# Three of eight weight chunks by another queue, as float32, with the cast on ScalarE and VectorE

## The edit

Chunks 0 to 4 of w_ada stay with Pool's casting queue. Chunks 5 to 7 are loaded as float32 (1 MB each) by SP's queue, between the x tiles of group 0, into the space of sections 4 to 6 of Win. VectorE casts the first 1024 columns of each to bfloat16 and ScalarE the other 1024. PE waits for both casts in place of the DMA. Pool issues sections 4 to 6 of w_in when the casts are done; sections 2 and 3 keep their place.

```diff
@@ -138,6 +138,7 @@
     GR6, SHR = (EEF[0:6, 1024 * i:1024 * i + 1024].rearrange("p (j c) -> p j c", j=2) for i in range(2))
     NGR = SG[0:6, 2:4, :]
     WA = [flat(X[:]).bitcast(BF16)[:, 2048 * k:2048 * k + 2048] for k in range(4)] + [flat(WOG[:])[:, 2048 * k:2048 * k + 2048] for k in range(4)]
+    WAF = {k: Win[:, k - 1, :, :].rearrange("p k c -> p (k c)").bitcast(F32) for k in (5, 6, 7)}
     SCB = IB[:, 1:3, :].rearrange("p a (k m) -> p (a k) m", m=128)
     ONEF = flat(QD[:]).bitcast(F32)[0:1, 0:128]
     MODC = flat(Q[:])[0:6, 0:2048]
@@ -365,7 +366,11 @@
             take(pe, ("mod", c), s_modc, (3, 4, 1, 2)[c])
         pe.wait_ge(s_sc.sem, 3)
         for k in range(8):
-            pe.wait_ge(d_wa[k].sem, 16)
+            if k < 5:
+                pe.wait_ge(d_wa[k].sem, 16)
+            else:
+                pe.wait_ge(s_sc.sem, k - 1)
+                pe.wait_ge(s_lb.sem, k - 2)
             for c in (2, 3, 0, 1):
                 i = mm(bank_of["modb", c][:, 0:512], SCB[:, k, :], WA[k][:, c * 512:(c + 1) * 512], False)
                 if k == 7:
@@ -724,6 +729,8 @@
         nc.scalar.activation(SCB, CT[:, :, 0:1].broadcast_to([128, 8, 128]), AF.Silu).then_inc(s_sc.sem, 1)
         for t in range(4):
             act_sq(act, 0, t)
+            if t > 0:
+                nc.scalar.activation(WA[t + 4][:, 1024:2048], WAF[t + 4][:, 1024:2048], AF.Copy)._wait_ge(d_wa[t + 4].sem, 16).then_inc(s_sc.sem, 1)
         for c in (0, 1):
             nc.scalar.activation(SHB[:, c * 512:c * 512 + 512], bank_of["modb", c][:, 0:512], AF.Copy)._wait_ge(s_modb.sem, 3 + c).then_inc(s_shb.sem, 1)
         for c in (2, 3, 0, 1):
@@ -1069,6 +1076,8 @@
         nc.vector.tensor_copy(ROWSS[0:1, :, :], g4(bank_of["rows"][0:1, 0:256]))._wait_ge(s_pmm.sem, 2).then_inc(s_row.sem, 1)
         nc.vector.tensor_copy(CG[:].rearrange("p g i -> p (g i)"), bank_of["cg"][:, 0:512])._wait_ge(s_pmm.sem, 3).then_inc(s_cg.sem, 1)
         nc.vector.tensor_copy(CGS[:].rearrange("p g i -> p (g i)"), bank_of["cgs"][:, 0:256])._wait_ge(s_pmm.sem, 4).then_inc(s_cg.sem, 1)
+        for k in (5, 6, 7):
+            nc.vector.tensor_copy(WA[k][:, 0:1024], WAF[k][:, 0:1024])._wait_ge(d_wa[k].sem, 16).then_inc(s_lb.sem, 1)
         dve.wait_ge(d_ng.sem, 16)
         for c in (2, 3):
             r = GB[:, (c % 2) * 512:(c % 2) * 512 + 512]
@@ -1541,7 +1550,7 @@
 
     def pool_wa(pool):
 
-        for k in range(8):
+        for k in range(5):
             pool.dma_start(out=WA[k], in_=w_adas[k * 128:(k + 1) * 128, :]).then_inc(d_wa[k].sem, 16)
 
     def pool_win(pool, a, b):
@@ -1666,7 +1675,10 @@
         pool_win(pool, 0, 2)
         pool_rstd(pool, 0, 0)
         pool_rstd(pool, 0, 1)
-        pool_win(pool, 2, 7)
+        pool_win(pool, 2, 4)
+        pool.wait_ge(s_sc.sem, 6)
+        pool.wait_ge(s_lb.sem, 5)
+        pool_win(pool, 4, 7)
         pool_wg(pool)
         pool_wf(pool, 4)
         pool_wf(pool, 5)
@@ -1812,6 +1824,8 @@
         sp.dma_start(out=GB[:], in_=ng_row.partition_broadcast(128)).then_inc(d_ng.sem, 16)
         for t in range(4):
             sp_xn(sp, 0, t)
+            if t > 0:
+                sp.dma_start(out=WAF[t + 4], in_=w_adas[(t + 4) * 128:(t + 5) * 128, :]).then_inc(d_wa[t + 4].sem, 16)
         sp.wait_ge(s_ez.sem, 1)
         sp.dma_start(out=GR6, in_=b_ada[:, 1024:2048].partition_broadcast(6)).then_inc(d_row.sem, 16)
         sp.dma_start(out=SHR, in_=b_ada[:, 0:1024].partition_broadcast(6)).then_inc(d_row.sem, 16)
```

## What the kernel has to compute

```python
mod = jax.nn.silu(c) @ w_ada + b_ada                  # w_ada: 1024 x 3072
shift, scale, gate = jnp.split(mod, 3, axis=-1)
h = rmsnorm(x, norm_g) * (1.0 + scale[:, None]) + shift[:, None]
z = h @ w_in                                          # w_in: 1024 x 3584
...                                                   # gMLP on u|v|ga, HGRN2 on q|f|i|gb
x = x + gate[:, None] * (jnp.concatenate([a_out, b_out], axis=-1) @ w_out)
y = rmsnorm(x, g_final) * (1.0 + scale_f) + shift_f   # scale_f, shift_f from c and w_ada_f
```

## Baseline

| | us |
|---|---|
| median of 3 runs | 1228.21 (1226.95 to 1229.9) |
| the profiled execution | 1228.46 |
| its span, slowest core (core 2) | 1226.9 |
| spans of the 8 cores | 1217.5 to 1226.9 |
| PE busy | 1152.9 (94%) |
| VectorE / ScalarE / GpSimd busy | 855.3 / 749.1 / 629.2 |
| mean granted TensorE clock of the cores | 0.977 to 0.984 |

### Its profile

One profiled execution on the slowest core, in us unless ns is written; L12 is line 12 of the kernel. 1 busy time (PEld: TensorE's weight loads), 2 busy tenths in 40 slices (PEclk: granted clock), 3 DMA queues, 4 the chain that ended last, 5 costly groups with the idle time before them and its releaser, 6 DMA issues.

```text
span 1226.9 us, 20271 instructions; the slowest of 8 cores (1217.5 to 1226.9 us)
## 1 busy us (share of the span) xinstructions
PE 1152.9 (94%) x6273; PEld 560.0 (46%) x6394; DVE 855.3 (70%) x1237; ACT 749.1 (61%) x1288; POOL 629.2 (51%) x554
## 2 busy tenths in 40 slices
PE   6797899999999999999999999999999999999954
PEld 2343344444445454544444454545444454545531
DVE  2516487777767686777777676867777776775766
ACT  1364455575767776575757776566757876665751
POOL 3204425555556545655555465555555555555556
PEclk9898899999999999999999999999999999999997
DMA  9999546244426894343446774453435872433293
GB/s 187 184 194 217 123 126 170 74 127 145 137 87 204 180 258 105 125 110 128 120 132 183 197 219 104 155 138 105 116 125 164 222 212 82 154 75 138 52 207 131
DMA packets 168127, 181.29 MB, mean 148 GB/s; under 512 B 125004, under 2 KB 131148, under 8 KB 167128
## 3 DMA queue, kind: packets, MB, share of 16 engines
q1 hardware_dynamic: 162000, 160.02, 45.3%
q0 software_dynamic: 6000, 19.92, 9.8%
q10 hardware_dynamic: 24, 0.05, 0.0%
HBM read 135.34 MB, written 35.45 MB: 139 GB/s over the span
## 4 chain that ended last, share of the span: by engine, by line
PE 81%; issue 6%; DVE 5%; DMA 4%; POOL 3%; ACT 0%; POOLq 0%; SPq 0%; DVEq 0%; ACTq 0%
PE bank L340 81%; DMA WOG<-w_adas 3%; DMA XU<-xp 1%; DVE XU L1128 1%; POOL X L1475 1%; DVE ST L1222 1%; DVE XU L1138 1%; DMA Win<-modscr 0%; DVE WOG L1166 0%; POOL QD L1529 0%; POOL XU L1501 0%; POOL Win L1475 0%; DVE EE L1271 0%; POOL KI L1527 0%; POOL RSV L1457 0%
## 5 line engine op out<-in xcount | busy, mean ns | idle before, releaser
L340 PE MATMUL bank<-HT,Win 128*128 128x512 bf16 (+1 forms) x2650 | 578.7, 368 | 5.4 <-DVE ST L1222 1.1
L340 PEld LDWEIGHTS bank<-HT,Win 128*128 128x128 bf16 x2720 | 250.2, 98 | 277.1 <-issue 5.3
L340 PE MATMUL bank<-Win,HT 128*128 128x512 bf16 (+1 forms) x1021 | 240.0, 385 | 2.6 <-ACT HT L741 0.5
L1475 POOL TENSOR_TENSOR X<-X,SHF 128x1024 f32<-128x1024 f32 x60 | 167.0, 2793 | 82.0 <-DVE X L1174 82.0
L1515 POOL TENSOR_TENSOR MIXA<-SG,KI 128x512 bf16<-128x512 f32 (+1 forms) x68 | 99.4, 1463 | 132.7 <-DVE KI L1245 132.6
L340 PEld LDWEIGHTS bank<-Win,HT 128*128 128x128 bf16 (+1 forms) x1048 | 101.5, 99 | 117.1 <-issue 8.2
L1128 DVE SCALAR_TENSOR_TENSOR XU<-XU,RSTD,GB 128x1024 f32<-128x1024 f32 x64 | 125.1, 1955 | 42.3 <-POOL RSTD L1446 42.1
L340 PE MATMUL bank<-WOG,MIXA 128*128 128x512 bf16 x506 | 125.1, 383 | 3.0 <-DVE Win L1303 2.5
L1527 POOL TENSOR_TENSOR KI<-TH,EE 128x512 bf16<-128x512 f32 x64 | 82.8, 1295 | 85.0 <-ACT EE L881 80.4
L340 PE MATMUL bank<-WOG,MIXB 128*128 128x512 bf16 x496 | 123.3, 381 | 2.1 <-DVE MIXB L1283 1.2
L1222 DVE SCALAR_TENSOR_TENSOR ST<-ST,DP,bank 128x128 f32<-128x128 f32 x240 | 67.5, 343 | 46.4 <-PE bank L340 38.4
(11 more groups left out here) (181 smaller groups left out, 1505.7 us busy)
## 6 DMA issues: line engine op xcount, KB each, us to landing
XU<-xp SPq DMA_DIRECT2D x63, 512.0 KB, 5.7
X<-xp SPq DMA_DIRECT2D x60, 512.0 KB, 6.0
yp<-X SPq DMA_DIRECT2D x60, 512.0 KB, 3.9
Win<-w_in POOLq DMA_DIRECT2D x7, 1024.0 KB, 37.7
SG<-w_outt SPq DMA_DIRECT2D x12, 512.0 KB, 6.1
X<-w_out SPq DMA_DIRECT2D x8, 512.0 KB, 11.3
RB<-w_outt SPq DMA_DIRECT2D x6, 512.0 KB, 6.4
EE<-w_outt SPq DMA_DIRECT2D x6, 512.0 KB, 6.1
```

The source lines that it names most:

```text
L340: return nc.tensor.matmul(out, lhsT, rhs, start=start, stop=True, skip_group_check=True)
L1475: nc.gpsimd.tensor_tensor(xr(q, t), xr(q, t), SHFS if GR[q].smp else two(SHF[:]), ALU.add)._wait_ge(s_fin.sem, s_fin.at(q, t)).then_inc(s_ ...
```

## On the chip

New time over old: 1.0061, so slower.

The changed kernel takes 1236.5 us against 1228.8 us (medians of 4 runs each). The ratio is 1.0061, with a 95% interval of 1.0042 to 1.0081: 0.6% slower. On another occasion, with 6 runs, the ratio was 1.0068 (1.0054 to 1.0082).

The account below looks back on a forecast made before the run. The prediction took the kernel to be bound by its DMA engines at the change. PE's late start (11 + 1.5 + about 1 + 0.5, about 14 us) less 6 given back made 1228.2 + 14 - 6 = 1236 us, range 1230.5 to 1243.

Parts of the forecast that it names:

- The DMA engines bound this part: From 5 to 42 us the engines are full, so work ahead of w_ada's last chunk counts, not the number of queues.
- A chunk as float32 costs 0.5 us more than as a cast: Loads of chunks 5 to 7: 3.6 us each as float32 against 3.1 us as a cast, 1.5 us more for three.
- Chunk 7 lands 12.4 us later: Two sections of w_in, 6.2 us each, run ahead of chunk 7: 12.4 or about 9 us later, 11 taken.
- The upper case: Both sections of w_in are done before chunk 7, which lands 12.4 us later.
- About 1 us for the cast: After the float32 chunk lands: about 1 us, as ScalarE's pass over 128x1024 float32 takes 1.06 us.
- 0.5 us as PE's clock stays low longer: At PE's start: its longer pause may keep the clock low a little longer, 0.5 us.
- PE starts 14 us late: PE's first product with Win, at 50.16 us before, starts about 14 us later.
- The fourth x tile of group 1 lands faster: This tile, 14.5 us in a full queue, lands faster; 6 us come back from PE's waits of 3.98 and 4.98 us.
- The engines have the same work in all: Over the DMA work in all: unchanged, so the next group's fourth x tile is asked for later and lands faster.
- The rest stays: After the give-back PE is the limit and the remaining lateness stays to the end: 1228.2 + 14 - 6 = 1236.
- The strongest rival: Two parallel queues give SP's large packets most of the engines: w_ada complete by 39 us, kernel 1225 us; faster 0.05.

## Looking back

### Why the prediction was right

The prediction was 1236 us (1230.5 to 1243) with 0.89 for slower; measured were 1236.5 us, 0.6% above the kernel before.

**The main cause** is the one it named: the last chunk of w_ada, chunk 7, is overtaken by the first two sections of w_in. Pool's queue comes to these after five chunks, and the DMA engines serve it beside SP's queue (58% and 40% of their time from 5 to 55 us). Both sections land (41.7 and 50.1 us) before chunk 7 does, at 55.2 us instead of 41.7. The number of sections that can get ahead was varied, and the rest follows it:

| | chunk 7 landed, us | first product with Win, us | ratio to before (95%) | typical core, us late |
|---|---|---|---|---|
| kernel before | 41.7 | 50.2 | 1 | 0 |
| float32 loads, sections held until chunk 6 is there | 43.5 | 52.9 | 0.9997 (0.9986 to 1.0009) | 1.1 |
| the same, held until chunk 7 is there | 43.6 | 54.4 | 1.0026 (1.0016 to 1.0037) | 3.2 |
| the change: two sections ahead | 55.2 | 65.1 | 1.0061 (1.0042 to 1.0081) | 9.0 |
| four sections ahead | 65.0 | 74.4 | 1.0117 (1.0102 to 1.0132) | 16.4 |
| all chunks cast by Pool's queue, two sections put ahead of the last three chunks | 55.8 | 64.3 | 1.0019 (0.9989 to 1.0049) | 5.5 |

The ratio compares the slowest cores. The last column is the median of the eight cores' spans, averaged over the compared runs, less the same figure of the kernel before measured beside them; its 95% margins are 0.7 to 1.0 us. It is the steadier of the two, as near the end of the span PE has a wait for GpSimd whose length differs from core to core: 0.4 to 7.5 us in one execution of the kernel before, 7.5 us on its slowest core.

The last row has no float32 load, no load of w_ada by SP's queue and no cast on another engine. So it is the order that delays chunk 7, and the order alone gives some 5.5 of the 9.0 us of loss. What the other 3.5 are comes below.

The steps, one by one:

- *The DMA engines bound this part, and the work ahead of the last chunk counts.* Right. The Trainium skill, "DMA: Bandwidth & Descriptors", section "Issuing engines are not separate DMA queues", says that DMAs started by ScalarE, SyncE or GpSimd run on the same 16 DMA engines and interleave, so that a second queue saves issue time alone. The trace agrees: the two queues' shares add up to 98% (to 104% from 5 to 42 us in the kernel before, so such shares are good to a few per cent).
- *A chunk as float32 costs 0.5 us more than as a cast.* Somewhat too much: 1 MB took 3.3 us by SP's queue, 0.5 MB written 3.06 us by Pool's, so 0.7 us for three in place of 1.5.
- *Chunk 7 lands 12.4 us later if both sections of w_in get ahead of it, 9 if SP's queue gets half of the engines; 11 was taken, 12.5 with the float32 bytes.* Measured 13.5 us. The upper case held: both sections were done first.
- *About 1 us for the cast.* 55.23 to 56.56 us, 1.3 us with the hand-over.
- *0.5 us as PE's clock stays low longer.* From PE's first product with chunk 7 to the first one with Win 8.5 us instead of 8.3, and the next 47 products 10.04 instead of 9.54 us: 0.7 us in all. The granted clock was 0.50 from 42 to 50 us, in which PE ran nothing.
- *PE starts 14 us late.* 14.9 us on the slowest cores, 14.4 us on the mean of the eight.
- *The fourth x tile of group 1 lands faster and 6 us of PE's waits of 3.98 and 4.98 us (up to 108.6 and 126.8 us), which stand behind it, come back.* Right, in mechanism and size: of 14.9 us of lateness, 8.9 are left at about 160 us. In every profile, on every core, PE goes on from the second of these waits 20.0 to 20.1 us after ScalarE has begun its pass over the fourth tile, with which the tile's norm starts. That pass begins at 106.8 us before, where ScalarE waits for the tile, and at 115.5 us after, 8.7 us later. The 6.2 us gained are: 5.4 as the tile takes 9.1 us to land instead of 14.5, 1.5 as it is asked for earlier after PE's first product with Win, less 0.8 in which ScalarE is busy when the tile is there. What PE does in between does not count. The wait of 3.98 us went, and without it the products behind it took 10.8 instead of 13.3 us, at a granted clock of 1.00 instead of 0.75; but PE then only waited longer for ScalarE, 6.60 us instead of 4.98.
- *The engines have the same work in all.* This step missed something. In the changed kernel Pool issues sections 2 and 3 at 53.1 us (it waits for the norm of group 0, whose fourth x tile now stands behind two chunks) and 4 to 6 at 56.9 us, and from 50 to 60 us the engines are busy only 75% (70 to 93% by core): 2.5 us lost. With the order alone changed, the engines stay full, the third x tile of group 1, for which ScalarE waits in both, is there at 95.2 us and not at 98.1, and the same product at about 160 us is 5.7 us late and not 8.9. These 3.2 us fit the 2.5 us and the 0.7 us of float32 bytes; that is read from the traces of the slowest cores and was not isolated, and the mean of the eight cores has 1.5 us there. The typical core has 3.5 us at the end. The casts are not in it: in a kernel without them, where PE multiplies other chunks in place of 5 to 7, the typical core still lost 8.6 us.
- *Some of the agreement is luck.* The named cause alone loses 5.5 us and not 8, as more than the forecast 6 us come back from it, and what came on top, beside an idle stretch of the engines that the prediction did not have, makes up the difference. The errors in the overtaking (too low) and in the float32 bytes (too high) also cancel in part.
- *The rest stays.* From the product at about 160 us to the end of the span it is 1072.2 us before and 1071.5 us after.

The strongest rival, w_ada complete by 39 us, had no run on its side: even with the sections of w_in out of the way chunk 7 landed at 43.5 us, 1.8 us later than with one queue.

With the sections held until chunk 6 is there, the same product at about 160 us is 2.0 us late, but the slowest core ends no later than before: from there to the end of the span it is 1068.8 us, where the others took 1070 to 1072. Most of this is PE's late wait for GpSimd, first in the kernel before, then in that one, each on its slowest core:

```profile
1196.27 0.23 PE L340 MATMUL bank<-HT 128*64 128x64 bf16 x1 [7.52 <-POOL HT L1529]
```

```profile
1194.84 0.23 PE L341 MATMUL bank<-HT 128*64 128x64 bf16 x1 [2.41 <-POOL HT L1538]
```

So that "no loss" is in part a lucky wait; the typical core's 1.1 us is the better figure.

What stays open: how the 3.5 us beyond the order divide between the idle stretch and the float32 bytes, and why the late wait differs so much between cores.

### What to carry to other kernels

When the DMA engines are full, as here, moving a transfer to another queue does not by itself make it sooner; it changes what it stands behind, and what moves up in the queue that it left may run ahead of it. List, for each load that something waits for, all that can be served before its last byte, on every queue, and hold back what is needed later, but release it a little before the urgent load is done: held until chunk 7 had landed, the engines stood idle for 5 us and the typical core lost 3.2 us; released at chunk 6, it lost 1.1. And a late start is not a late end: 14.9 us became 8.2, because a later transfer then landed faster. So follow a shift to the event on which the later waits hang (here ScalarE's pass over one tile), and not by the lengths of the waits, which only trade with each other. And when the time is that of the slowest core, look at the other cores before a small difference is believed.

### What the runs showed of the hardware

- In the share of engine time a plain load counted by the float32 read costs about what a casting load does: 3.3 us per MB by SP's queue, 6.1 us per MB written, so 3.06 per MB read, by Pool's. The cast in the DMA was as good as free here.
- Alone, SP's queue was quicker than beside the other: between 35 and 40 us, with the sections of w_in held back until chunk 7 had landed, it had the engines to itself (99% of their time) and moved 1.72 MB, 2.9 us per MB, against 3.3 us per MB in the changed kernel, where both queues had work.
- Behind a pause of PE of 3.98 us the next products took 13.3 us, at a granted clock of 0.75; without the pause the same products took 10.8 us, at 1.00. It cost this kernel nothing, as PE next waited for ScalarE in either case.
